# Mixture-of-experts stage of a decoder step: tokens gathered for four experts at once, and down rows kept in another order

## The chip, the cores and the metric

The kernel runs on one core of one Trainium2 chip. The metric is the device time of one execution in microseconds (us), as the median of several runs. Before the change it is 1179.06 us (three runs, 1178.21 to 1182.37).

## The reference, cut to what matters

The kernel computes one inference step of a two-layer decoder for 264 tokens (256 prompt, 8 sample) of width 1024 in float32. Layer 0 has a gated-MLP token mixer, layer 1 block-sparse attention; each ends with the mixture of experts that the change touches. A router picks one group of four experts per token and the best two experts in it; each of the 16 experts is a gated MLP of inner width 512:

```python
gates = jnp.sum(jax.nn.one_hot(e_ids, N_EXPERTS, dtype=jnp.float32) * w_top[..., None], axis=-2).astype(x.dtype)
y = jnp.zeros_like(x)
for e in range(N_EXPERTS):
    he = jax.nn.silu(h @ w_gate[e]) * (h @ w_up[e])
    y = y + gates[..., e:e + 1] * (he @ w_down[e])
return y
```

## The kernel before

The 16 experts are worked through as 8 pairs (`NPAIR`), in both layers by the same code. An expert gets up to 64 of the 264 tokens (`CAP`); a pair has 128 slots. The token rows `hr` lie in three tiles of 128, 128 and 8 tokens. For pair i (L1001 to L1041 on TensorE):

- **gate and up** (L1013): products of `hg`, the pair's gathered tokens, with the pair's weights, 512 columns each. The two experts use the left and right 64 columns of the array side by side. Gate goes to bank 2, up to bank 3.
- **scatter** of pair i-1 (L994): eight products, one for each eighth j of the model width, of the weights `dr[:, j:D:KT]` (every eighth element of a row) with `sT`, the transposed gate-weighted one-hot matrix, 264 columns. VectorE adds each to `xT` (L1454, `y_added`).
- **heT** (L1022): four transposes of `he`, the activated inner values, copied to SBUF by ScalarE (L639).
- **gather** for pair i+1 (L927): for each of the eighths k and the three token tiles a product of `hr` with the one-hot matrix `hot`, 128 columns: 24 matmuls into banks 0 and 1. ScalarE copies bank 0 into `hg` (L619, `hg_lo`), VectorE bank 1 (L1405, `hg_hi`). The gather of pair 0 stands ahead of the loop.
- **sT** (L1030): three transposes of `ghot` (made from `hot` by GpSimd, L530), copied by VectorE (L1466).
- **down** (L1041): products of `heT` with the down weights into banks 4 and 5; ScalarE (L644) and VectorE (L1473) copy them into `dr` during the next pair's gate product.

`hot` for a pair is made by VectorE (L1399). A float32 matmul is two passes in the trace, each with its own load of the stationary operand, and rows count passes: 48 for a gather, 16 for a scatter, 64 for gate and up, 32 for down.

The order on each engine is written by hand and kept by semaphores. TensorE's loop body holds an odd pair and then an even one (pairs 1 and 2, 3 and 4, 5 and 6); pairs 0 and 7 stand outside it. The weights come through eight ring slots of 2 MiB. One expert's gate, up or down matrix fills a slot, so a pair needs six loads, 12.58 MB in all. SyncE issues them in one order (`load_pair`, L431): gate of pair i once the gate product of pair i-2 is done, up of pair i once the up product of i-1 is done (`up_out`), down of pair i once the down product of i-1 is done (`down_out`). Gate weights have two pairs of slots in turn, up and down one each. So while pair i runs, the ring gets down(i), gate(i+1) and up(i+1), in that order, up(i+1) not before the up product of pair i has ended. TensorE waits for both experts' weights ahead of each of the three products (`arrived`).

## Time and profile before

| | us |
|---|---|
| median of three runs | 1179.06 |
| lowest, highest | 1178.21, 1182.37 |
| span of the profiled execution | 1183.5 |
| TensorE busy in it | 1068.1 |
| expert stage of layer 0, first gather to last scatter | 267 to 552 |
| the same of layer 1 | 892 to 1177 |

A profile shows one execution, here 4.4 us longer than the median. A matmul is pipelined: its recorded duration is longer than the distance to the next, so the cost of a row of matmuls is its length in the chain of work divided by their count. The chain of work is followed back from the last instruction to what released each one. Times of a stretch are given from the start of the span.

### The profile page before, as it was taken

The page shows a single profiled execution, that of the slowest core. Times are in us where ns is not written, and L with a number is a line of the kernel's source. Part 1 is how long each engine was busy: PE and PEld are TensorE (multiplying, and loading weights), DVE is VectorE, ACT ScalarE, POOL GpSimd, SP SyncE. Part 2 cuts the span into 40 slices and gives each one's busy share as a digit, 9 for nine tenths or more (in the row PEclk, how much of TensorE's full clock was granted, in tenths as well). Part 3 has the DMA queues.
Part 4 walks back from the last instruction along what each step waited for, and adds up shares of the span by engine and source line. Part 5 has one row for each costly group of instructions (what it writes and reads, how often), then busy time and mean ns, then how long its engine had stood idle before and what let it go on. Part 6 is the DMA issues. An engine that isn't in the chain of part 4 may idle for free.

```text
span 1183.5 us, 14135 instructions
## 1 busy us (share of the span) xinstructions
PE 1068.1 (90%) x5078; PEld 686.2 (58%) x5078; DVE 408.0 (34%) x1753; ACT 145.3 (12%) x322; POOL 35.8 (3%) x56
## 2 busy tenths in 40 slices
PE   6599999989999999998999957574989999999997
PEld 4488889965455555445776734233765455554444
DVE  2034440031112121204676699987031122112113
ACT  1001001021000000002121211111121000000001
POOL 0100000010000000000000000000010000000000
PEclk9799999999999999998999967777998999999999
DMA  9802536054868998889234499999731858988881
GB/s 378 302 9 72 178 127 284 1 226 173 320 248 356 383 400 354 353 348 416 116 142 179 158 353 408 408 408 416 305 143 65 356 212 366 417 355 355 351 350 50
DMA packets 57999, 320.68 MB, mean 271 GB/s; under 512 B 6186, under 2 KB 7594, under 8 KB 47306
## 3 DMA queue, kind: packets, MB, share of 16 engines
q1 hardware_dynamic: 52880, 312.56, 66.1%
q0 software_dynamic: 1424, 5.37, 1.3%
q10 hardware_dynamic: 3634, 1.98, 0.6%
q8 instruction: 33, 0.54, 0.2%
q14 instruction: 28, 0.23, 0.1%
HBM read 315.53 MB, written 4.36 MB: 270 GB/s over the span
## 4 chain that ended last, share of the span: by engine, by line
PE 82%; DVE 10%; ACTq 3%; issue 2%; DMA 1%; SPq 1%; ACT 1%; DVEq 0%
PE bank L1013 19%; PE bank L927 11%; PE bank L1041 10%; PE bank L818 8%; PE bank L994 6%; PE bank L862 5%; PE bank L1097 5%; DVE ring L1525 4%; PE bank L1212 3%; PE bank L1250 3%; PE bank L1078 2%; PE bank L755 2%; PE bank L813 1%; DMA ring<-in_cache_k 1%; PE bank L765 1%
## 5 line engine op out<-in xcount | busy, mean ns | idle before, releaser
L1013 PE MATMUL bank<-ring,arena 128*64 128x512 f32 x1024 | 225.9, 600 | 3.2 <-DVE arena L1405 3.2
L1013 PEld LDWEIGHTS bank<-ring,arena 128*64 128x64 f32 x1024 | 76.2, 138 | 149.1 <-issue 145.6
L927 PE MATMUL bank<-arena 128*128 128x128 f32 (+1 forms) x768 | 136.6, 308 | 1.9 <-DVE xT L1454 1.9
L818 PE MATMUL bank<-arena,ring 128*128 128x264 f32 x512 | 123.4, 400 | 16.0 <-ACT arena L597 13.0
L927 PEld LDWEIGHTS bank<-arena 128*128 128x128 f32 (+1 forms) x768 | 105.1, 189 | 33.8 <-issue 5.0
L818 PEld LDWEIGHTS bank<-arena,ring 128*128 128x128 f32 x512 | 99.1, 197 | 34.4 <-ACT arena L597 13.4
L1041 PE MATMUL bank<-ring,arena 128*64 128x512 f32 x512 | 113.4, 595 | 0.3 <-issue 0.3
L1525 DVE CUSTOM_DVE_ANT_0 ring<-ring,bank 128x128 f32<-128x128 f32 x512 | 111.4, 282 | 5.2 <-DMA ring<-in_cache_k 2.2
L1460 DVE TENSOR_TENSOR arena<-arena,bank 128x512 f32<-128x512 f32 x16 | 11.0, 688 | 214.3 <-PE bank L1013 214.3
L1041 PEld LDWEIGHTS bank<-ring,arena 128*64 128x64 f32 x512 | 36.2, 137 | 63.9 <-issue 63.6
L994 PEld LDWEIGHTS bank<-arena 128*128 128x128 f32 x256 | 63.4, 333 | 15.7 <-issue 11.4
L994 PE MATMUL bank<-arena 128*128 128x264 f32 x256 | 70.3, 420 | 1.7 <-ACT arena L644 1.7
L1097 PE MATMUL bank<-arena,ring 128*128 128x264 f32 x256 | 62.8, 401 | 3.0 <-DVE arena L1279 3.0
L862 PE MATMUL bank<-arena,ring 128*128 128x264 f32 x256 | 63.5, 408 | 0.0
L862 PEld LDWEIGHTS bank<-arena,ring 128*128 128x128 f32 x256 | 61.7, 334 | 2.2 <-DVE xT L1343 2.2
L1454 DVE TENSOR_TENSOR xT<-xT,bank 128x264 f32<-128x264 f32 x128 | 55.0, 429 | 13.0 <-PE bank L994 7.8
L1405 DVE COPY arena<-bank 128x512 f32<-128x512 f32 x16 | 11.1, 692 | 137.0 <-PE bank L927 137.0
L1097 PEld LDWEIGHTS bank<-arena,ring 128*128 128x128 f32 x256 | 49.4, 197 | 14.0 <-DVE arena L1279 3.4
L1212 PE MATMUL bank<-ring,arena 128*32 128x512 f32 x256 | 43.2, 835 | 0.0
L1473 DVE COPY arena<-bank 128x512 f32<-128x512 f32 x16 | 11.1, 692 | 90.1 <-PE bank L1041 90.1
L1525 DVE DVE_READ_ACCUMULATOR2_ANT arena<- 128x1 f32 x512 | 41.8, 82 | 0.0
L1492 DVE RECIPROCAL arena<-arena 128x264 f32<-128x264 f32 x16 | 28.8, 1803 | 24.9 <-ACT arena L670 24.9
(205 smaller groups left out, 856.2 us busy)
## 6 DMA issues: line engine op xcount, KB each, us to landing
ring<-in_moe_w_gate SPq DMA_DIRECT2D x32, 2048.0 KB, 16.8
ring<-in_moe_w_up SPq DMA_DIRECT2D x32, 2048.0 KB, 14.7
ring<-in_moe_w_down SPq DMA_DIRECT2D x32, 2048.0 KB, 12.5
ring<-in_cache_k SPq DMA_DIRECT2D x64, 512.0 KB, 7.5
ring<-in_cache_v SPq DMA_DIRECT2D x64, 512.0 KB, 6.0
ring<-in_a_w_in SPq DMA_DIRECT2D x8, 2048.0 KB, 26.2
ring<-in_a_w_out SPq DMA_DIRECT2D x4, 2048.0 KB, 8.0
ring<-in_w_kv SPq DMA_DIRECT2D x4, 2048.0 KB, 24.1
```

What stands on the lines that cost most here:

```text
L818: return mm(bank[:, 0:T], slot(base + k // 2, 2)[:, k % 2, j * P:(j + 1) * P], hT[:, k, :], start=(k == 0), stop=(k == KT - 1))
L862: last = mm(PB[j % 2][:, 0:T], slot(c // 4, 4)[:, c % 4, j:D:KT], vT[:, c, :], start=(c == 0), stop=(c == CT - 1))
L927: last = mm(PB[k // 4][:, (k % 4) * P:(k % 4 + 1) * P], hr[0:n, t, k * P:(k + 1) * P], hot[0:n, t, :, :].rearrange("p e s -> p (e s)"), st ...
L994: last = mm(y_bank(i, j)[:, 0:T], dr[:, j:D:KT], sT, start=True, stop=True)
L1013: last = mm(bank[64 * e:64 * e + 64, :], hg[:, k, CAP * e:CAP * (e + 1)], slot(base + e, KT)[:, k, :], start=(k == 0), stop=(k == KT - 1))
L1041: last = mm(PB[4 + half][64 * e:64 * e + 64, :], heT[:, f, CAP * e:CAP * (e + 1)], slot(down[0] + e, FT)[:, f, 512 * half:512 * (half + 1) ...
L1097: last = mm(acc(g)[:, 0:T], w, h[:, k, :], start=(k == 0), stop=(k == KT - 1))
L1212: last = mm(PB[4][32 * q:32 * q + 32, :], pe4[:, c, g, :], W[:, v_slot + g // 4, (g % 4) * D + 512 * half:(g % 4) * D + 512 * (half + 1)], ...
L1250: last = mm(PB[j % 2][:, 0:T], slot(W_O + h // 4, 4)[:, h % 4, j:D:KT], aT[:, h, :], start=(h == 0), stop=(h == H - 1))
L1454: v.tensor_tensor(xT[:, j, :], xT[:, j, :], y_bank(i, j)[:, 0:T], ALU.add).then_inc(moe_done if isinstance(i, int) and i == NPAIR - 1 else ...
L1492: link(v.reciprocal(rsh, rmh))
L1525: last = v.tensor_tensor_reduce(kb, kb, PB[6 + half][:, i * P:(i + 1) * P], 1.0, 0.0, ALU.mult, ALU.add, sc[:, c, g, h:h + 1])
```

## The change

Four experts (two pairs) get one one-hot matrix `hot` with 256 slots, and one gather of 24 matmuls with 256 columns serves both pairs. It runs in the odd pairs only, and ahead of the loop for pairs 0 and 1. A bank of 512 values now holds two eighths k instead of four, so the gather goes in four rounds of six matmuls through banks 0 and 1; round 2 waits for the copy of round 0 (`hg_lo`), round 3 for that of round 1 (`hg_hi`). The even pair's products read the first 128 slots of `hg`, the odd pair's the second 128. GpSimd still makes `ghot` for a pair at a time, from half of `hot`. The copies into `dr` now reorder: they read the bank at every eighth element and write rows in which each j has its 128 values together, so the scatter loads `dr[:, j, :]`. `hg`, `hot` and `dr` have other places or shapes. Loads, slots and the order on SyncE are untouched.

```diff
-        hot = region(7296, 3, 2, CAP)
+        hot = region(14700, 3, 4, CAP)
-        hg = region(8328, KT, P)
+        hg = region(12600, KT, 2 * P)
-        dr = region(10888, D)
+        dr = region(10888, KT, P)
+        def rows_of(half):
+            return dr[:, :, 64 * half:64 * half + 64], PB[4 + half][:, :].rearrange("q (p k) -> q k p", k=KT)
...
-                def copy_hg(i):
-                    act.wait_ge(gather_out[l], i + 1)
-                    nc.scalar.activation(hg[:, 0:4, :], PB[0][:, :].rearrange("p (k s) -> p k s", k=4), ACT.Copy)\
-                        .then_inc(hg_lo[l], 1)
+                def copy_hg(q):
+                    for r in (0, 2):
+                        act.wait_ge(gather_out[l], 4 * q + r + 1)
+                        nc.scalar.activation(hg[:, 2 * r:2 * r + 2, :], PB[0][:, :].rearrange("p (k s) -> p k s", k=2),
+                                             ACT.Copy).then_inc(hg_lo[l], 1)
...
-                        nc.scalar.activation(dr[:, 0:512], PB[4][:, :], ACT.Copy).then_inc(dr_lo[l], 1)
+                        nc.scalar.activation(*rows_of(0), ACT.Copy).then_inc(dr_lo[l], 1)
...
-                def gather(i):
-
-                    pe.wait_ge(hot_made[l], i + 1)
-                    for k in range(KT):
-                        for t, (t0, n) in enumerate(TILES):
-                            last = mm(PB[k // 4][:, (k % 4) * P:(k % 4 + 1) * P], hr[0:n, t, k * P:(k + 1) * P],
-                                      hot[0:n, t, :, :].rearrange("p e s -> p (e s)"), start=(t == 0), stop=(t == 2))
-                    last.then_inc(gather_out[l], 1)
+                def gather(q):
+
+                    pe.wait_ge(hot_made[l], q + 1)
+                    for r in range(4):
+                        if r >= 2:
+                            pe.wait_ge((hg_lo, hg_hi)[r % 2][l], 2 * q + 1)
+                        for k in (2 * r, 2 * r + 1):
+                            for t, (t0, n) in enumerate(TILES):
+                                last = mm(PB[r % 2][:, (k % 2) * 2 * P:(k % 2 + 1) * 2 * P],
+                                          hr[0:n, t, k * P:(k + 1) * P],
+                                          hot[0:n, t, :, :].rearrange("p e s -> p (e s)"), start=(t == 0), stop=(t == 2))
+                        last.then_inc(gather_out[l], 1)
...
-                            last = mm(y_bank(i, j)[:, 0:T], dr[:, j:D:KT], sT, start=True, stop=True)
+                            last = mm(y_bank(i, j)[:, 0:T], dr[:, j, :], sT, start=True, stop=True)
...
-                        pe.wait_ge(hg_lo[l], i + 1)
-                        pe.wait_ge(hg_hi[l], i + 1)
+                        if not odd:
+                            pe.wait_ge(hg_lo[l], i + 2)
+                            pe.wait_ge(hg_hi[l], i + 2)
+                        own = CAP * 2 * odd
...
-                        if not last_pair:
-                            gather(i + 1)
+                        if odd and not last_pair:
+                            gather(nth)
...
-                        v.tensor_copy(dr[:, 512:D], PB[5][:, :]).then_inc(dr_hi[l], 1)
+                        v.tensor_copy(*rows_of(1)).then_inc(dr_hi[l], 1)
```

TensorE before, in the loop, from the end of a pair's scatter to its down product; `bank` is PSUM, `arena` the SBUF area of all small tiles, `ring` the weight slots, and REGISTER_ALU and ISA rows only prepare a wait or an address:

```order
L994 MATMUL bank<-arena 128x264
L1020 ISA
L1022 MATMUL bank<-consts,arena 128x128 x4
L924 REGISTER_ALU
L927 MATMUL bank<-arena 128x128 x24
L1030 MATMUL bank<-consts,arena 128x128 x2
L1030 MATMUL bank<-consts,arena 128x8
L1041 MATMUL bank<-ring,arena 64x512 x16
```

After, in an odd pair (the lines moved down by 14 to 16):

```order
L1036 ISA
L1038 MATMUL bank<-consts,arena 128x128 x4
L934 REGISTER_ALU
L940 MATMUL bank<-arena 128x256 x12
L937 ISA
L940 MATMUL bank<-arena 128x256 x12
L1046 MATMUL bank<-consts,arena 128x128 x2
L1046 MATMUL bank<-consts,arena 128x8
L1057 MATMUL bank<-ring,arena 64x512 x16
```

And after, in an even pair:

```order
L1008 MATMUL bank<-arena 128x264
L1034 REGISTER_ALU
L1036 ISA
L1038 MATMUL bank<-consts,arena 128x128 x4
L1046 MATMUL bank<-consts,arena 128x128 x2
L1046 MATMUL bank<-consts,arena 128x8
L1057 MATMUL bank<-ring,arena 64x512 x16
```

The 24 matmuls of a gather have left every even pair, where the transposes of `he` are now followed by three transposes and the down product; in odd pairs they are twice as wide.

ScalarE before, the loop body for one pair (silu, copy of heT, copy of bank 0, copy of the down rows):

```order
L637 ACTIVATE arena<-bank 128x512
L639 ACTIVATE arena<-bank 128x512
L618 REGISTER_ALU
L619 ACTIVATE arena<-bank 128x512
L644 ACTIVATE arena<-bank 128x512
```

After, the loop body for an even and an odd pair:

```order
L645 ACTIVATE arena<-bank 128x512
L647 ACTIVATE arena<-bank 128x512
L652 ACTIVATE arena<-bank 128x8x64
L644 REGISTER_ALU
L645 ACTIVATE arena<-bank 128x512
L647 ACTIVATE arena<-bank 128x512
L626 ISA
L627 ACTIVATE arena<-bank 128x512
L626 REGISTER_ALU
L627 ACTIVATE arena<-bank 128x512
L652 ACTIVATE arena<-bank 128x8x64
```

The two copies of bank 0 now stand together in the odd pair, and the copy of the down rows has the shape 8x64.

## Rows read from the trace of the kernel before

**Rows 1.** The page: shares of the chain that ended last, by engine and line.

```profile
PE 82%; DVE 10%; ACTq 3%; issue 2%; DMA 1%; SPq 1%; ACT 1%; DVEq 0%
```

**Rows 2.** Chain of work, pair 4: start us, length us, what, passes.

```profile
414.05 13.73 PE bank L1013 x64
427.78 4.16 PE bank L994 x16
...
432.41 0.12 issue
432.52 8.51 PE bank L927 x48
441.03 0.53 PE bank L1030 x3
441.56 7.02 PE bank L1041 x32
```

**Rows 3.** Groups by line, engine and shape: count, busy us, mean ns of one.

```profile
L818 PEld LDWEIGHTS bank<-arena,ring 128*128 128x128 f32 x512 | 99.1, 197 | 34.4 <-ACT arena L597 13.4 <-DVE arena L1279 3.8
...
L927 PEld LDWEIGHTS bank<-arena 128*128 128x128 f32 x512 | 67.6, 192 | 18.3 <-issue 4.7
...
L994 PEld LDWEIGHTS bank<-arena 128*128 128x128 f32 x256 | 63.4, 333 | 15.7 <-issue 11.4 <-ACT arena L644 3.4 <-DVE xT L1454 0.7
```

**Rows 4.** Chain of work in layer 0's token mixer, products of 264 columns.

```profile
108.37 24.92 PE bank L818 x112
...
135.01 3.76 PE bank L818 x16
```

**Rows 5.** Timeline of pair 2: start us, length us, engine, line, operation.

```profile
358.67 4.21 PE L994 MATMUL bank<-arena 128*128 128x264 f32 x16
...
359.56 3.79 DVE L1454 TENSOR_TENSOR xT<-xT,bank 128x264 f32<-128x264 f32 x8
```

**Rows 6.** Timeline of pair 0, which has no scatter.

```profile
294.53 8.41 PE L927 MATMUL bank<-arena 128*128 128x128 f32 x48
294.73 0.60 ACT L639 ACTIVATE arena<-bank 128x512 f32<-128x512 f32 x1 [7.78 <-PE bank L1022]
...
303.39 1.08 PE L1041 MATMUL bank<-ring,arena 128*64 128x512 f32 x4
```

**Rows 7.** Chain of work of pair 7, which has no gather.

```profile
517.62 13.73 PE bank L1013 x64
...
536.61 0.17 issue
536.78 7.10 PE bank L1041 x32
```

**Rows 8.** SyncE's timeline, second load of up weights: in pair 2, in pair 4.

```profile
359.20 0.38 SPq L410 DMA_DIRECT2D ring<-in_moe_w_up  x1
...
428.25 0.38 SPq L410 DMA_DIRECT2D ring<-in_moe_w_up  x1
```

**Rows 9.** The same two loads: KB and us from issue to landing.

```profile
ring<-in_moe_w_up SPq DMA_DIRECT2D x1, 2048.0 KB, 19.6
...
ring<-in_moe_w_up SPq DMA_DIRECT2D x1, 2048.0 KB, 18.4
```

**Rows 10.** Stretches: us, busy of each engine, granted clock, DMA share, GB/s.

```profile
277.00:293.00 16.00, 15.47 (x64) 5.93 (x64) 0.56 (x1) 0.60 (x1) 0.00 (x0) 0.89 0.36 132
...
379.50:414.00 34.50, 34.34 (x171) 17.96 (x168) 6.41 (x13) 2.39 (x4) 0.83 (x1) 1.00 0.89 365
...
415.00:445.00 30.00, 29.84 (x149) 16.43 (x147) 5.72 (x12) 1.79 (x3) 0.83 (x1) 1.00 1.01 412
446.00:448.00 2.00, 2.00 (x12) 0.60 (x10) 0.00 (x0) 0.00 (x0) 0.00 (x0) 1.00 0.00 0
```

**Rows 11.** Chain of work: restart of TensorE ahead of pair 0.

```profile
276.64 0.89 issue
277.53 15.66 PE bank L1013 x64
```

**Rows 12.** Timeline, copies of the down rows from their banks in pair 7.

```profile
543.90 0.60 ACT L644 ACTIVATE arena<-bank 128x512 f32<-128x512 f32 x1 [7.33 <-PE bank L1041]
543.90 0.69 DVE L1473 COPY arena<-bank 128x512 f32<-128x512 f32 x1 [6.82 <-PE bank L1041]
```

**Rows 13.** Copies with reordered writes, last ones of the kernel: ns min/median/max.

```profile
L742 ACT ACTIVATE arena<-bank x3: 1085/1112/1123, 1177.5 to 1179.3; 128x512 f32<-128x512 f32 x2, 8x512 f32<-8x512 f32 x1
L1627 DVE COPY arena<-bank x3: 1056/1068/1075, 1176.8 to 1178.6; 128x512 f32<-128x512 f32 x2, 8x512 f32<-8x512 f32 x1
```

**Rows 14.** The page: GB/s moved in the 40 slices of the span.

```profile
GB/s 378 302 9 72 178 127 284 1 226 173 320 248 356 383 400 354 353 348 416 116 142 179 158 353 408 408 408 416 305 143 65 356 212 366 417 355 355 351 350 50
```

More of the change, by code:

```diff
@@ L634, in moe, with pair @@
                 with act.Else():
-                    def pair(i, last):
+                    def pair(i, next_four):
                         act.wait_ge(gate_out[l], i + 1)
@@ L640, in pair @@
                             .then_inc(heT_made[l], 1)
-                        if not last:
-                            copy_hg(i + 1)
+                        if next_four is not None:
+                            copy_hg(next_four)
                         act.wait_ge(down_out[l], i + 1)
-                        nc.scalar.activation(dr[:, 0:512], PB[4][:, :], ACT.Copy).then_inc(dr_lo[l], 1)
-                    with act.Fori(0, NPAIR - 1) as i:
-                        pair(i, False)
-                    pair(NPAIR - 1, True)
+                        nc.scalar.activation(*rows_of(0), ACT.Copy).then_inc(dr_lo[l], 1)
+                    with act.Fori(0, NPAIR // 2 - 1) as q:
+                        pair(2 * q, None)
+                        pair(2 * q + 1, q + 1)
+                    pair(NPAIR - 2, None)
+                    pair(NPAIR - 1, None)
                 act.nop()
@@ L1012, in pair @@
                                 for e in range(2):
-                                    last = mm(bank[64 * e:64 * e + 64, :], hg[:, k, CAP * e:CAP * (e + 1)],
+                                    last = mm(bank[64 * e:64 * e + 64, :], hg[:, k, own + CAP * e:own + CAP * (e + 1)],
                                               slot(base + e, KT)[:, k, :], start=(k == 0), stop=(k == KT - 1))
@@ L1455, in add_y, with pair @@
                                 moe_done if isinstance(i, int) and i == NPAIR - 1 else y_added[l], 1)
-                    def pair(i, first, last):
+                    def pair(q, second, first=False, last=False):
+                        i = 2 * q + second
                         dve.wait_ge(silu_made[l], i + 1)
@@ L1460, in pair @@
                         v.tensor_tensor(he, sg, PB[3][:, :], ALU.mult).then_inc(he_made[l], 1)
-                        if not first:
+                        if second or not first:
                             add_y(i - 1)
-                        if not last:
-                            copy_hg(i + 1)
+                        if second and not last:
+                            copy_hg(q + 1)
                         dve.wait_ge(sT_out[l], i + 1)
                         v.tensor_copy(sT, PB[7][:, 0:T]).then_inc(sT_made[l], 1)
-                        if not last:
-                            if not isinstance(i, int) or i < NPAIR - 2:
-                                dve.wait_ge(ghot_made[l], i + 2)
-                                onehot(i + 2)
+                        if not second and not last:
+                            dve.wait_ge(ghot_made[l], i + 2)
+                            onehot(q + 1)
                         dve.wait_ge(down_out[l], i + 1)
-                        v.tensor_copy(dr[:, 512:D], PB[5][:, :]).then_inc(dr_hi[l], 1)
-                    dve.wait_ge(ghot_made[l], 1)
-                    onehot(1)
-                    pair(0, True, False)
-                    with dve.Fori(1, NPAIR - 2) as i:
-                        pair(i, False, False)
-                    pair(NPAIR - 2, False, False)
-                    pair(NPAIR - 1, False, True)
+                        v.tensor_copy(*rows_of(1)).then_inc(dr_hi[l], 1)
+                    pair(0, 0, first=True)
+                    pair(0, 1)
+                    with dve.Fori(1, NPAIR // 2 - 1) as q:
+                        pair(q, 0)
+                        pair(q, 1)
+                    pair(NPAIR // 2 - 1, 0, last=True)
+                    pair(NPAIR // 2 - 1, 1, last=True)
                     add_y(NPAIR - 1)
```

43 lines of the change are left out of this document (24 added, 19 removed).

## Prediction, made before the run

> **What bounds the kernel now.** I read the page's chain of work first: 82% of the span lies on TensorE [rows 1]. Then I took one pair of the expert stage in the chain: pair 4 starts at 414.05 and its down product ends at 448.58, so a pair takes 34.53 us: gate and up 13.73, scatter 4.16, 0.58 until the gather starts, gather 8.51, sT 0.53, down 7.02 [rows 2]. Six pairs a layer repeat this. There is no wait for weights in it. What TensorE loses inside those numbers is seen per pass. A gather pass takes 8.51/48 = 177 ns with 128 columns. Products of 264 columns take 24.92/112 = 222.5 ns [rows 4], and the 512-column products, two of which run side by side, 13.73/32 = 429 ns [rows 2]. The last two lie on a line of 0.83 ns a column, which would give 109 ns at 128 columns. The gather is above it because each pass loads 128 stationary columns, 192 ns each when recorded alone [rows 3]: it is bound by loads. The scatter takes 4.16/16 = 260 ns for 264 columns, above the 222.5; its loads take 333 ns, those of the 264-column products 197 [rows 3].
>
> The second resource is the ring. In pair 4 the weights moved at 412 GB/s for 30 us and not at all in the 2 us after 446 [rows 10]. The second up load was issued at 428.25 and landed 18.4 us later [rows 8, 9]: 32.6 us after the pair's start. The next pair needs it at 34.53 + 13.73/2 = 41.4 us, so 8.8 us are to spare. In pair 2 (started at 345.0) it was 359.20 + 19.6, 33.8 us after the start [rows 8, 9].
>
> **The change part by part**, for one layer; minus is time saved.
>
> *Wider gather.* On the line above a 256-column pass costs 215.8 ns, more than the 177 that the loads need, so the gather of two pairs takes 48 x 0.2158 = 10.36 us instead of 2 x 8.51. The other end is 3.76/16 = 235 ns, the highest rate of 264-column passes in the mixer [rows 4], or 11.28 us. I take 10.36: the long row of 112 passes has no other work at its edges. An odd pair grows by 1.85, an even one loses 8.51, and the first gather grows by 1.85. The waits between rounds cost nothing: a round lasts 2.6 us, and a copy of the round before last takes 0.60 or 0.69 us [rows 12] on an engine that is free by then.
>
> *Contiguous scatter weights.* Passes fall to 222.5 ns: 16 x (260 - 222.5) = -0.60 us in each of the seven pairs with a scatter. The bounds are 0 (VectorE's eight adds, 3.79 us long, set the pace) and -0.60. The adds last 0.43 each and 3.44 in a row, and they end just after the scatter [rows 5], so TensorE paces them; I take -0.60.
>
> *What loses its cover.* In an even pair the gather no longer hides ScalarE's copy of heT. Pair 7 shows that order now: from its start to its down product 536.78 - 517.62 = 19.16 us [rows 7]. With 7.02 for down and -0.60 an even pair would take 25.58 us, were the weights there. In pair 0 the copy runs from 294.73 to 295.33; with the 0.17 us that pair 7 shows behind it [rows 7] down starts at 295.5 instead of 303.39 [rows 6]: -7.9. An odd pair takes 34.53 - 0.60 + 1.85 = 35.78.
>
> *Reordered copies of the down rows.* They now read PSUM at every eighth element. No row has that. Below, the price is 0; the nearest row is a copy of the same size that writes at every eighth element, 1.11 us on ScalarE and 1.07 on VectorE [rows 13] against 0.60 and 0.69 [rows 12]; a gain is excluded, since the same 512 values move. I take the nearest row. In seven pairs gate and up (13.7 us) hide it, and would up to a price of 13 us. Only behind pair 7 is it open: +0.5, less about 0.2 from the shorter loads of the last scatter: +0.3 (0 to +0.5 with the other end). The Trainium skill, PSUM — Partial Sum Buffer, section Specifications (TRN2), gives PSUM 8-byte cachelines and says that a non-contiguous access pattern slows matmuls significantly; it prices no copy, and no run here shows it yet. By such a rule the two copies would be slower still, and seven of eight pairs would not feel it.
>
> *The ring, which becomes late.* An even pair of 25.58 us asks the next pair's up weights at 25.58 + 6.87 = 32.45 us after its start. They can't come sooner: up(i+1) waits for this pair's up product, and the three groups of loads queue behind each other without a gap. Landing at 32.6 plus the 0.12 us that a restart takes [rows 2] gives 32.72; in pair 2, 33.92. So the odd pair's up product starts then, whatever TensorE saves. The wait of TensorE holds up nothing else that matters: ScalarE and VectorE have only this pair's silu and product behind it. One group of 4.19 MB at 412 GB/s takes 10.2 us, so gate weights land about 10 us earlier, and the down weights 10 us later, at 42 to 43 us, needed at 25.6 + 28.8 = 54. Loads of the next round start when the odd pair ends, at 32.72 + 35.78 - 6.87 = 61.63 us. Two pairs need six groups; at the 412 GB/s of [rows 10] that is 25.2 MB in 61.1 us. It just fits, so the ring starts each even pair nearly empty, as now. Pairs 2 and 3 together take 33.92 + 28.91 = 62.83, pairs 4 and 5 61.63, against 69.06 now: -6.2 and -7.4. Pair 6 ends, for the chain, at 32.72 - 6.87 = 25.85: -8.7. Pair 7: -0.6. Behind the stage nothing is late: the next weights are asked for by progress and not by time.
>
> The sum for a layer: first gather +1.85, pair 0 -7.9, pair 1 +1.25, pairs 2 and 3 -6.2, 4 and 5 -7.4, 6 -8.7, 7 -0.6, end +0.3: **-27.4 us**. Two layers: -54.8. On the profiled execution 1183.5 - 54.8 = 1128.7; that execution stands 4.4 us above the median, so the median should be 1179.06 - 54.8 = 1124.3.
>
> **The rivals.** (a) *No wait for up weights*, because they land a little earlier: 1.5 + 0.3 + 0.3 a layer less, **1120**. (b) *The gather pass costs 235 ns*: 0.92 us in four gathers a layer, **1131.6**. (c) *Strided loads don't set the scatter's pace*, so that part does nothing. Then +0.6 in pairs 1, 3, 5 and 7, and 0.3 in 4 and 6, where the wait absorbs the rest: 3.0 a layer, **1130.4**. Against it stand 333 and 197 ns.
>
> (d) *The ring can't run without its pauses.* From the start of pair 1 to the up product of pair 7 it must bring 17 groups, 71.3 MB; my sum gives 35.78 + 62.83 + 61.63 + 32.72 = 193.0 us, or 370 GB/s. The slices of this stage in layer 1 show 350 to 356 [rows 14], but they contain the pauses. Were 355 a ceiling, it would be 200.9 us: +7.9 a layer, **1140**. Against it: 412 GB/s over 30 us [rows 10], and four slices in a row of 408 to 416 in the attention [rows 14]. The Trainium skill, SBUF — State Buffer, section The DMA setup-cost knee, puts HBM at about 358 GB/s per NeuronCore. By that the stretch would take 199.2 us and the kernel 1137; the 412 GB/s of this trace speak against it.
>
> (e) *Slower: the new waits cost the clock.* Ahead of pair 0 TensorE idles 0.89 us, and the gate and up that follow take 15.66 instead of 13.73, at a granted clock of 0.89 of the 2.4 GHz level against 1.00 in later pairs [rows 10, 11]. If each of the three waits a layer sent the odd pair to the 1.2 GHz level for the rest of it, its 28.9 us would double: 6 x 28.9 = 173, **1297**. It decides from 9.1 us lost per wait. Against it: the waits are 0.3 us long, 1.5 at most, and the one like it cost 1.9.
>
> **How the numbers follow.** Forecast 1124 (1120 to 1128, with rival a in it): 0.65. b: 0.10. c: 0.07. d: 0.10. e: 0.02. Something unnamed, mostly weights later than in the rows: 0.06. The range 1117 to 1138 holds the forecast, a to c and a milder d, and leaves out about 0.14. The measurement tells 0.5% from no change. Faster by more: 0.96; within: 0.02; slower: 0.02.
>
> **What the profile after should show.** Gather: 48 passes in 10.4 us, in odd pairs alone, with no idle time between rounds. Scatter: 16 passes in 3.6 us, loads near 190 ns. Pair 2 to 5: starts 25.9 and 35.8 us apart in turn, and a wait of TensorE for the ring in the middle of each odd pair's weights, 1.5 us in pair 3, 0.3 in 5 and 7. The DMA pause of [rows 10] is gone in even pairs. The reordered copies take 1.1 us. I am wrong if gather passes are well above 216 ns, if up weights land later than 34 us after an even pair's start, or if the granted clock falls in odd pairs.

## The result, and the profile after

The changed kernel takes **1151.77 us** (median of four runs, 1149.22 to 1154.08) against 1179.02 us for the kernel before in the same comparison (four runs, 1178.21 to 1182.37). The ratio is 0.9757, with a 95% interval of 0.9729 to 0.9785: 27.3 us less, about half of the forecast 54.8, and above the upper end of the range.

The view to begin with is the page's share of the chain that ended last, now of the kernel after. It answers to [rows 1]: TensorE still sets the end, with 79% instead of 82%.

```profile
PE 79%; DVE 12%; ACTq 3%; issue 2%; DMA 2%; ACT 1%; SPq 1%; DVEq 0%
```

The chain of work of the kernel after, over pairs 2 and 3 of layer 0 (start us, length us, what, passes). It answers to [rows 2]; L1029 is gate and up, L1008 the scatter, L1057 down, L940 the gather, L1046 sT.

```profile
343.24 13.73 PE bank L1029 x64
356.98 3.77 PE bank L1008 x16
...
362.01 7.09 PE bank L1057 x32
369.10 13.93 PE bank L1029 x64
383.03 3.77 PE bank L1008 x16
...
387.38 13.54 PE bank L940 x48
400.93 0.52 PE bank L1046 x3
401.45 7.02 PE bank L1057 x32
```

Pair 2, the even one, runs from 343.24 to 369.10: 25.86 us, where 25.58 was forecast. The scatter takes 3.77 instead of 4.16. What stands out is the gather: the forecast was 10.36 us for 48 passes, and it takes **13.54**, or 282 ns a pass instead of 216. Over eight gathers (four a layer) that is 8 x 3.18 = 25.4 us, nearly all that is missing.

The wait for up weights that the forecast put into the middle of gate and up of the odd pairs is there. The chain of work of the kernel after, in pair 7 of layer 0 and in pair 3 of layer 1, where the 64 passes fall into two pieces:

```profile
499.82 6.87 PE bank L1029 x32
506.68 1.21 issue
...
976.80 6.87 PE bank L1029 x32
983.67 1.29 issue
```

In pair 3 of layer 0 the same wait is inside the 13.93 us above (13.73 without it). The idle times of the six waits add up to 0.2 + 0.24 + 1.21 us in layer 0 (pairs 3, 5, 7) and 1.29 + 0.21 + 0.07 in layer 1: 3.2 us in the kernel. Behind a wait the second half also takes 7.09 instead of 6.87 us, so that gate and up of the six pairs together are 4.1 us longer than without waits. The forecast, which had counted the restart in, was 4.2.

Stretches of the kernel after: pair 0's gate and up, the whole of pair 2, the whole of pair 3 (us, busy of each engine with its instructions, granted clock, DMA share, GB/s). They answer to [rows 10].

```profile
279.04:294.70 15.66, 15.65 (x64) 5.86 (x64) 0.00 (x0) 0.60 (x1) 0.00 (x0) 0.89 0.39 144
...
343.20:369.10 25.90, 25.66 (x123) 11.12 (x121) 6.09 (x12) 1.79 (x3) 0.83 (x1) 1.00 0.95 392
369.10:408.50 39.40, 39.24 (x169) 19.11 (x167) 6.44 (x13) 2.99 (x5) 0.83 (x1) 1.00 0.91 381
```

The granted clock stays at 1.00 of the 2.4 GHz level through both pairs, in spite of the wait in the second, and the ring moves 392 GB/s over a whole even pair, where before it had a pause in each pair.

Issue and landing of the second up load in the kernel after, in pair 6 of layer 0 (first SyncE's timeline: start us, length us; then KB and us to landing, as in [rows 8, 9]):

```profile
488.16 0.38 SPq L414 DMA_DIRECT2D ring<-in_moe_w_up  x1
```

```profile
ring<-in_moe_w_up SPq DMA_DIRECT2D x1, 2048.0 KB, 19.6
```

It landed 488.16 + 19.6 - 473.96 = 33.8 us after the pair's start; the one of pair 2, in the same two views, 357.44 + 18.4 - 343.24 = 32.6. Both values were there in the kernel before, in other pairs. The landing at 507.76 is followed by TensorE's second half at 507.89. In the kernel after, the second up load lands 32.6, 32.9 and 33.8 us after the start of pairs 2, 4 and 6 in layer 0, and 33.9, 32.6 and 32.7 in layer 1. Behind the two late ones TensorE is idle for 1.2 to 1.3 us, behind the others for 0.24 at most.

Pair 0 in the chain of work of the kernel after, against [rows 6]: ScalarE's copy of heT (L647) now stands on the chain, and down starts 0.14 us behind it.

```profile
279.04 15.66 PE bank L1029 x64
...
296.24 0.61 ACT arena L647
296.85 0.14 issue
296.98 7.09 PE bank L1057 x32
```

Pair 0 ends at 296.98 + 7.09 = 304.07, 25.03 us after its start; before, pair 0 took 277.53 to 310.48, 32.95 us. That is -7.92, as forecast.

**Where the rest was lost**, seen in the load engine. The timeline of weight loads in the kernel after, inside a gather (start us, length us, what, count, idle time before it):

```profile
327.20 0.73 PEld L940 LDWEIGHTS bank<-arena 128*128 128x128 f32 x4 [0.33 <-issue]
328.27 0.29 PEld L940 LDWEIGHTS bank<-arena 8*128 8x128 f32 x2 [0.33 <-issue]
328.89 0.73 PEld L940 LDWEIGHTS bank<-arena 128*128 128x128 f32 x4 [0.33 <-issue]
```

For each eighth k the gather has two tiles of 128 tokens (four loads) and one of 8 tokens (two loads). From 327.20 to 328.89 are 1.69 us for six passes; eight of these are the 13.5 us. Inside a group of four the loads follow each other every 0.18 us. At each change between 128 rows and 8 rows of stationary operand, in either direction, the load engine stands idle for 0.33 us. And the loads alone, by line and shape, of the kernel after (count, busy us, mean ns of one), against [rows 3]:

```profile
L1008 PEld LDWEIGHTS bank<-arena 128*128 128x128 f32 x256 | 46.8, 190 | 22.6 <-issue 11.4 <-ACT arena L652 3.4 <-DVE xT L1472 1.0
...
L940 PEld LDWEIGHTS bank<-arena 128*128 128x128 f32 x256 | 44.3, 193 | 24.5 <-issue 20.9
...
L940 PEld LDWEIGHTS bank<-arena 8*128 8x128 f32 x128 | 18.7, 182 | 21.3 <-issue 21.3
```

The scatter's loads took 333 ns in [rows 3] and take 190 now. In the gathers, 8 x 13.6 = 109 us, the load engine is idle for 24.5 + 21.3 us. That led to the theory that the experiments test: **the gather pays some 0.2 us at each change of the number of rows**, whatever its width, and the 177 ns a pass of the kernel before were not the pace of its loads. There are 16 changes in a gather's tiles: 15 between its first and its last pass, and one behind it, since it ends with 8 rows and sT begins with 128.

The copies of the down rows, with their reads at every eighth element, in the kernel after (ns min/median/max, of all 16):

```profile
L652 ACT ACTIVATE arena<-bank x16: 597/597/598, 304.1 to 1134.8; 128x512 f32<-128x512 f32 x16
```

```profile
L1490 DVE COPY arena<-bank x16: 691/692/693, 304.1 to 1134.8; 128x512 f32<-128x512 f32 x16
```

They take what they took in [rows 12], 0.60 and 0.69 us.

### The profile page after: what moved, and what is told of

Same layout as the page of the kernel before. It is cut to its first block, busy times and chain, and to the rows that moved or that the text cites. A ratio compares the mean times of both kernels' runs of the same rounds, so it can differ in the third digit from the quotient of the medians.

```text
span 1148.4 us, 13283 instructions
## 1 busy us (share of the span) xinstructions
PE 1031.8 (90%) x4694; PEld 635.9 (55%) x4694; DVE 406.1 (35%) x1745; ACT 145.4 (13%) x322; POOL 35.8 (3%) x56
## 4 chain that ended last, share of the span: by engine, by line
PE 79%; DVE 12%; ACTq 3%; issue 2%; DMA 2%; ACT 1%; SPq 1%; DVEq 0%
PE bank L1029 20%; PE bank L1057 10%; PE bank L940 9%; PE bank L828 8%; PE bank L872 5%; PE bank L1113 5%; DVE ring L1542 4%; PE bank L1008 3%; PE bank L1228 3%; PE bank L1266 3%; PE bank L1094 2%; DVE xT L1472 2%; PE bank L765 2%; PE bank L823 1%; DMA ring<-in_cache_k 1%
## 5 line engine op out<-in xcount | busy, mean ns | idle before, releaser
L1029 PE MATMUL bank<-ring,arena 128*64 128x512 f32 x1024 | 227.3, 600 | 4.5 <-issue 4.4
L1029 PEld LDWEIGHTS bank<-ring,arena 128*64 128x64 f32 x1024 | 82.2, 138 | 146.0 <-issue 146.0
L1057 PE MATMUL bank<-ring,arena 128*64 128x512 f32 x512 | 113.4, 595 | 2.1 <-issue 1.3
L940 PE MATMUL bank<-arena 128*128 128x256 f32 (+1 forms) x384 | 109.3, 415 | 1.0 <-DVE xT L1472 1.0
L940 PEld LDWEIGHTS bank<-arena 128*128 128x128 f32 (+1 forms) x384 | 63.0, 189 | 45.8 <-issue 42.3
L1057 PEld LDWEIGHTS bank<-ring,arena 128*64 128x64 f32 x512 | 39.7, 137 | 62.7 <-issue 62.6
L1008 PE MATMUL bank<-arena 128*128 128x264 f32 x256 | 63.4, 393 | 1.8 <-ACT arena L652 1.7
L1008 PEld LDWEIGHTS bank<-arena 128*128 128x128 f32 x256 | 46.8, 190 | 22.6 <-issue 11.4
L1113 PEld LDWEIGHTS bank<-arena,ring 128*128 128x128 f32 x256 | 48.5, 194 | 13.6 <-DVE arena L1295 3.4
```

What stands on the lines that cost most here:

```text
L940: last = mm(PB[r % 2][:, (k % 2) * 2 * P:(k % 2 + 1) * 2 * P], hr[0:n, t, k * P:(k + 1) * P], hot[0:n, t, :, :].rearrange("p e s -> p (e s ...
L1008: last = mm(y_bank(i, j)[:, 0:T], dr[:, j, :], sT, start=True, stop=True)
L1029: last = mm(bank[64 * e:64 * e + 64, :], hg[:, k, own + CAP * e:own + CAP * (e + 1)], slot(base + e, KT)[:, k, :], start=(k == 0), stop=(k ...
L1057: last = mm(PB[4 + half][64 * e:64 * e + 64, :], heT[:, f, CAP * e:CAP * (e + 1)], slot(down[0] + e, FT)[:, f, 512 * half:512 * (half + 1) ...
L1113: last = mm(acc(g)[:, 0:T], w, h[:, k, :], start=(k == 0), stop=(k == KT - 1))
```

## The experiments

All are on one core; each ratio is against runs of the kernel before on the same chip, whose medians were 1179.6, 1180.7 and 1181.4 us in the three groups. Names that begin with a_ are variants of the kernel after, with b_ of the kernel before.

### a_full3: the gather's third tile with 128 rows

Rows 8 to 127 of the third tile of `hot` hold zeros, since no token has a rank there, so all three tiles can be given to TensorE with 128 rows. No change of rows is left in the gather or right behind it.

```diff
-                                          hr[0:n, t, k * P:(k + 1) * P],
-                                          hot[0:n, t, :, :].rearrange("p e s -> p (e s)"), start=(t == 0), stop=(t == 2))
+                                          hr[0:P, t, k * P:(k + 1) * P],
+                                          hot[0:P, t, :, :].rearrange("p e s -> p (e s)"), start=(t == 0), stop=(t == 2))
```

> The kernel after, but the gather's third token tile is read with all 128 rows of hr and hot instead of 8 (rows 8 to 127 of hot are zero, so the sums are the same). Theory S (row switch): in the trace after, passes with the same number of rows follow each other every 0.215 us, and each change between 128-row and 8-row weights costs 0.203 us more, 16 changes a gather, 3.25 us. Then this gather takes 48 x 0.2145 = 10.3 us instead of 13.54, four gathers a layer save 26 us: about 1126 us against 1152. Theory C (the wide pass itself): 256 columns cost 282 ns a pass, for instance for the way they are written; then nothing changes, 13.5 us a gather, 1152 us.

Measured: **1123.65 us** (1122.85 to 1125.88), ratio 0.9528 (0.9498 to 0.9558). In the chain of work of a_full3, pair 3 of layer 0, its gather, and below pair 3 of layer 1:

```profile
361.48 6.87 PE bank L1029 x32
368.34 0.39 issue
...
380.18 10.62 PE bank L940 x48
390.80 0.37 PE bank L1046 x3
...
955.63 6.87 PE bank L1029 x32
962.50 1.25 issue
```

And the weight loads of a_full3 in a gather, in the same view as above:

```profile
323.97 3.86 PEld L940 LDWEIGHTS bank<-arena 128*128 128x128 f32 x18
```

These are the last eighteen loads of the gather, one every 0.214 us, without an idle stretch that the view shows. Six of them take 1.29 us, against 1.69 with two changes, so of the 0.33 us that the load engine stands idle at a change about 0.2 are lost and the rest is made up by the faster loads between. The gather falls from 13.54 to 10.62 us with more rows in it and not fewer: (13.54 - 10.62)/15 = 0.195 us for each change inside it. The 16th change shows in sT, which takes 0.37 us where the kernel after has 0.52. 10.62/48 = 221 ns a pass of 256 columns, which is the 216 of the forecast's line with 0.3 us at the edges.

### b_full3: the same in the kernel before

The same edit to the gather of 128 columns. If 128-column passes were bound by their loads, a third tile of 128 rows could not make them faster.

```diff
-                            last = mm(PB[k // 4][:, (k % 4) * P:(k % 4 + 1) * P], hr[0:n, t, k * P:(k + 1) * P],
-                                      hot[0:n, t, :, :].rearrange("p e s -> p (e s)"), start=(t == 0), stop=(t == 2))
+                            last = mm(PB[k // 4][:, (k % 4) * P:(k % 4 + 1) * P], hr[0:P, t, k * P:(k + 1) * P],
+                                      hot[0:P, t, :, :].rearrange("p e s -> p (e s)"), start=(t == 0), stop=(t == 2))
```

> The kernel before with the same edit alone: third tile read with 128 rows. Theory S: passes follow every 0.11 us, a gather takes 5.4 us instead of 8.51, 16 gathers save about 50 us: 1129 us. The theory of the prediction (the load of 128 stationary columns sets 177 ns a pass at 128 columns): nothing changes, 1179 us.

Measured: **1131.1 us** (1129.57 to 1134.36), ratio 0.9589 (0.9556 to 0.9623). The gather in the chain of work of b_full3, and its loads by shape:

```profile
352.21 5.62 PE bank L927 x48
```

```profile
L927 PEld LDWEIGHTS bank<-arena 128*128 128x128 f32 x768 | 87.8, 193 | 4.7 <-issue 4.7
```

5.62 us instead of 8.51: (8.51 - 5.62)/15 = 0.193 us a change, the same as with 256 columns. (At a change the load engine of the kernel before was idle for only 15.5/128 = 0.12 us, by its row for 8-row loads below. So that idle time marks a change, but isn't its price.) The loads are still recorded with 193 ns each, and yet a pass with its load goes by every 5620/48 = 117 ns. So the duration of a recorded load is not the distance to the next one: loads overlap each other. The 117 ns are 8 above the forecast's line. Here the load engine is busy for 87.8 of the gathers' 89.5 us, so the loads may set this pace; no run tells. Two edited lines of the old kernel are worth 48 us, nearly twice the whole change under study.

### a_snake: half as many changes

The tile order turns round for every other k, so that the 8-row tiles of two k stand side by side: 8 changes a gather instead of 16, and the same work.

```diff
-                            for t, (t0, n) in enumerate(TILES):
+                            order = (0, 1, 2) if k % 2 == 0 else (2, 1, 0)
+                            for nth_t, t in enumerate(order):
+                                n = TILES[t][1]
...
-                                          hot[0:n, t, :, :].rearrange("p e s -> p (e s)"), start=(t == 0), stop=(t == 2))
+                                          hot[0:n, t, :, :].rearrange("p e s -> p (e s)"), start=(nth_t == 0), stop=(nth_t == 2))
```

> The kernel after, with the order of the token tiles turned round for every odd eighth k (2, 1, 0 instead of 0, 1, 2), so that two 8-row tiles stand together and the changes of row count fall from 16 to 8 a gather. Work and sizes are the same. Theory S: a gather takes 13.54 - 8 x 0.203 = 11.9 us, the kernel 1152 - 13 = 1139 us. Theory C: 13.5 us, 1152 us.

Measured: 1137.23 us (1135.91 to 1140.51), ratio 0.9639 (0.9605 to 0.9674). The gather and sT in its chain, and the loads on the timeline:

```profile
450.27 12.18 PE bank L942 x48
462.45 0.37 PE bank L1048 x3
```

```profile
452.38 1.59 PEld L942 LDWEIGHTS bank<-arena 128*128 128x128 f32 x8 [0.33 <-issue]
454.30 0.72 PEld L942 LDWEIGHTS bank<-arena 8*128 8x128 f32 x4 [0.33 <-issue]
```

All eight changes lie inside the gather, which now ends with 128 rows: (12.18 - 10.62)/8 = 0.195 us a change, as with fifteen, and sT takes 0.37 us. The cost goes with the number of changes and not with the number of short tiles, which is the same as in the kernel after.

### a_rows64: is it the smallness of the tile?

The third tile gets 64 rows instead of 8.

```diff
-                                          hr[0:n, t, k * P:(k + 1) * P],
-                                          hot[0:n, t, :, :].rearrange("p e s -> p (e s)"), start=(t == 0), stop=(t == 2))
+                                          hr[0:max(n, 64), t, k * P:(k + 1) * P],
+                                          hot[0:max(n, 64), t, :, :].rearrange("p e s -> p (e s)"), start=(t == 0), stop=(t == 2))
```

> The kernel after, third tile read with 64 rows instead of 8 (rows 8 to 63 of hot are zero). Theory S, if any change of the row count costs: gather 13.5 us, 1152 us as after. If only a very small tile costs: gather near 10.3 us, 1126 us. Theory C: 13.5 us.

Measured: 1153.2 us (1152.11 to 1154.48), ratio 0.9776 (0.9746 to 0.9805), the time of the kernel after. The gather in its chain, and the loads of the third tile by shape:

```profile
388.84 13.56 PE bank L940 x48
```

```profile
L940 PEld LDWEIGHTS bank<-arena 64*128 64x128 f32 x128 | 18.8, 184 | 21.3 <-issue 21.3
```

13.56 us, 0.196 a change: 64 rows cost what 8 rows cost. It is the change of the number of rows that costs, not how few they are. `hr` and `hot` always change their rows together, so whether the stationary or the moving operand matters is not shown.

### b_rows and b_full3_rows: the change's parts in the kernel before

b_rows makes only the second part of the change, the order of the down rows; b_full3_rows adds the 128-row third tile to it, still with one narrow gather a pair. The diff is that of b_rows, with `rows_of` as in the change; b_full3_rows has b_full3's as well.

```diff
-        dr = region(10888, D)
+        dr = region(10888, KT, P)
...
-                        nc.scalar.activation(dr[:, 0:512], PB[4][:, :], ACT.Copy).then_inc(dr_lo[l], 1)
+                        nc.scalar.activation(*rows_of(0), ACT.Copy).then_inc(dr_lo[l], 1)
...
-                            last = mm(y_bank(i, j)[:, 0:T], dr[:, j:D:KT], sT, start=True, stop=True)
+                            last = mm(y_bank(i, j)[:, 0:T], dr[:, j, :], sT, start=True, stop=True)
...
-                        v.tensor_copy(dr[:, 512:D], PB[5][:, :]).then_inc(dr_hi[l], 1)
+                        v.tensor_copy(*rows_of(1)).then_inc(dr_hi[l], 1)
```

> The kernel before with the down rows part alone (reordered copies, contiguous loads of the scatter). The trace after shows a scatter of 3.77 instead of 4.16 us and copies of unchanged length (0.60 and 0.69 us): 14 x 0.39 plus about 0.3 behind each layer's last pair, 6 us: 1173 us. If the reordered reads cost something in this place or the scatter is paced by VectorE's adds: 1176 to 1179.

> The kernel before with two edits: the third token tile read with 128 rows, and the down rows stored in the order of the scatter's loads; the gather stays 128 columns wide and one a pair. Theory S: this has everything of the change that counts but the wide gather, and no changes of row count. Gather 5.6 us a pair, scatter 3.8. From the 1131 us of the narrow gather with 128 rows, 14 scatters save 0.4 us each: 1125.5 us, within 0.3% of the wide gather with 128 rows (1123.7). If widening itself had been worth what the prediction gave it, this kernel would stay 20 us or more above that one.

Measured for b_rows: 1172.77 us (1170.29 to 1174.85), ratio 0.9938 (0.991 to 0.9965). For b_full3_rows: 1127.56 us (1123.02 to 1128.18), ratio 0.9547 (0.9525 to 0.957). The scatter in the chain of work of b_rows, then scatter and gather in that of b_full3_rows:

```profile
357.99 3.77 PE bank L998 x16
```

```profile
347.28 3.77 PE bank L998 x16
...
351.64 5.62 PE bank L931 x48
```

The order of the down rows alone is worth 0.39 us in each of 14 scatters, 5.5 us, and in the traces another 0.40 and 1.01 us behind the last pairs of the two layers, 6.9 in all. The medians differ by 8.0, with an interval on the ratio that reaches from 4 to 11 us, which holds both. And b_full3_rows can't be told from a_full3 by its ratio (0.9547 against 0.9528, intervals that overlap): once the changes of rows are gone, one wide gather of 10.62 us stands against two narrow ones of 2 x 5.62 = 11.24, 0.62 us for two pairs. Against it stand the copy of heT that loses its cover and the waits for up weights: pairs 2 and 3 of a_full3 take 62.57 us, two pairs of b_full3_rows 2 x 31.10 = 62.20. Over both expert stages the traces have 511.2 and 511.5 us. Of its 511.2, a_full3 idles 3.1 in waits for up weights and b_full3_rows none, so the ring takes back most of what the wide gather could still gain; b_full3_rows moves 404 GB/s over four whole pairs. **Widening pays almost only because it halves the number of changes.**

### a_norows: the change without the order of the down rows

```diff
-        dr = region(10888, KT, P)
+        dr = region(10888, D)
...
-                            last = mm(y_bank(i, j)[:, 0:T], dr[:, j, :], sT, start=True, stop=True)
+                            last = mm(y_bank(i, j)[:, 0:T], dr[:, j:D:KT], sT, start=True, stop=True)
```

(The two copies are as before, too.)

> The kernel after with the down rows part undone: wide gather alone, 8-row third tile. Theory: scatter back at 4.16 us, but in pairs 2, 4 and 6 the longer even pair only eats the wait for the ring, so undoing costs 0.39 x 4 + 0.2 a layer and up to 0.39 x 3 less the waits, about 4 to 6 us: 1156 to 1158 us. Together with the down rows part alone this shows whether the two parts add up.

Measured: 1155.43 us (1154.2 to 1158.48), ratio 0.9789 (0.9767 to 0.9811), 3.7 us above the kernel after by the medians, a little under the 4 to 6 expected. The two intervals overlap, so the size is uncertain. Pair 3 of layer 1 in its chain shows one reason why it is less than the 6.9 us of b_rows: the slower scatter of the even pair comes out of the wait for up weights, 0.95 us where the kernel after has 1.29.

```profile
982.63 6.87 PE bank L1029 x32
989.50 0.95 issue
```

### a_full3_lessdown and a_full3_less1: is it the ring?

Is it the transfers that make TensorE wait in the odd pairs? a_full3_lessdown is a_full3 with only three of four row groups of each down matrix loaded, so that a pair brings 11.5 MB instead of 12.58. It leaves out a quarter of the down weights. a_full3_less1 leaves them out in layer 1 alone.

```diff
-                        sp.dma_start(slot(first + e, k), weights[bass.ds(2 * i + e, 1)].rearrange("e p k n -> (e p) k n"))\
-                            .then_inc(full[first + e], 16)
+                        part = slot(first + e, k)
+                        whole = weights[bass.ds(2 * i + e, 1)].rearrange("e p k n -> (e p) k n")
+                        if k == FT and layer == 1:
+                            part, whole = part[:, 0:3, :], whole[:, 0:3, :]
+                        sp.dma_start(part, whole).then_inc(full[first + e], 16)
```

(a_full3_lessdown has the condition without `layer == 1`.)

> The kernel after with the third tile read with 128 rows, and with only three quarters of each down matrix loaded (rows f = 3 are left out, so the products use what lay in the slot). That takes 1 MB of 12.6 MB a pair off the ring. Theory R (an odd pair's up product waits for the ring, which needs 32.6 us from the start of an even pair): up weights land 2.5 us sooner, the waits of 0.2 to 1.3 us in the middle of pairs 3, 5 and 7 vanish, about 1.5 us a layer, 3 us in all against the same kernel with full loads: 1120.5 us. If the waits come from something else they stay, and the time is 1123.7.

Measured: 1754.32 us, ratio 1.488. This time says nothing about the ring. The costliest group of this run's page, with 27% of the chain that ended last, is of a line that a_full3 doesn't run at all:

```profile
L971 PE MATMUL bank<-arena,ring 128*128 128x264 f32 x2048 | 472.6, 394 | 92.8 <-DMA ring<-in_moe_w_down 92.8
```

That is the branch for an expert with more than 64 tokens, which works through all tokens for every expert. It runs from 871 us on, so layer 0's changed output seems to have changed the routing of layer 1. Layer 0 itself still ran the usual branch, and its trace does speak: gate and up of pairs 3, 5 and 7 take 13.73, 13.73 and 13.75 us in one piece, where a_full3 idles 0.39, 0.13 and 1.06 us. A lesson for experiments: where control flow depends on data, leave out data only behind the last decision.

> The kernel after with the third tile read with 128 rows, and in layer 1 alone only three quarters of each down matrix loaded (rows f = 3 left out; nothing routes tokens after layer 1, so the path taken is the same). Layer 0 is unchanged. Theory R (the ring is late for the up product of odd pairs): the same kernel with full loads waits 1.25 us in the middle of pair 3's weights in layer 1, 0.12 and 0.16 in pairs 5 and 7. With 1 MB less a pair the up weights land about 2.5 us earlier and all three waits are gone, -1.5 us: 1122 us; layer 0 keeps waits of up to 1.2 us. If the waits are not the ring's, layer 1 keeps them.

Measured: 1124.65 us (1122.24 to 1127.03), ratio 0.9521 (0.9479 to 0.9564): in the total nothing can be told, since 1.5 us were at stake. In the trace it can. The chain of work of a_full3_less1, pair 7 of layer 0 (weights complete) and pair 3 of layer 1 (fewer down weights):

```profile
488.50 6.87 PE bank L1032 x32
495.37 0.88 issue
...
961.59 13.73 PE bank L1032 x64
```

In layer 0 there are still waits (0.21, 0.17, 0.88 us in pairs 3, 5, 7). In layer 1 the 64 passes of pair 3, which had 1.25 us of wait in a_full3, are in one piece, and so they are in every pair of that layer. The second up load of pairs 2, 4 and 6 lands there 15.6 to 16.9 us after its issue, against 18.4 to 19.7 in the same layer of a_full3. The waits are waits for the ring.

### a_full3_fill: is TensorE's work in the even pair worth anything?

If up weights are late in the odd pair, work put into the even pair should cost nothing up to the length of the wait. This is a_full3 with eight filler passes ahead of sT in even pairs.

```diff
+                        if not odd and not first:
+                            keep_clock(4)
```

> The kernel after with the third tile read with 128 rows, and four matmuls of 128 columns (8 passes, 0.9 us of TensorE) that nothing uses, added to pairs 2, 4 and 6 of each layer ahead of the sT transposes. Theory R: the up weights of pairs 3, 5 and 7 land no later for it, so each wait shrinks by what was added and the pairs grow only by the rest: where the wait was 1 us or more, nothing is lost; of 5.4 us added some 2.5 are absorbed: 1126.5 us. If the waits are not the ring's, they stay and all is added: 1129 us.

Measured: 1128.44 us (1124.26 to 1130.36), ratio 0.9557 (0.9511 to 0.9604); its span of 1125.3 us is 4.2 above that of a_full3. The chain of work, end of pair 2 and start of pair 3 in layer 1 (the filler is L884):

```profile
950.83 1.16 PE bank L884 x8
...
959.37 6.87 PE bank L1029 x32
966.24 0.71 issue
966.95 7.09 PE bank L1029 x32
```

The wait shrinks from 1.25 to 0.71 us, and the up product of the odd pair starts 34.14 us after the even pair's start in layer 1, 33.97 without the filler. An even pair takes 26.56 us with the filler, 25.86 without (0.70, since the filler covers part of the wait for the copy of heT). Of these 0.70 us 0.17 show here and the rest was free.

The other five places are less clean, because the time from issue to landing changes by about 1 us from run to run. In layer 0 the second up load of pair 2 took 19.6 us instead of 18.8, and the wait in pair 3 grew from 0.39 to 0.49; that of pair 6 took 18.5 instead of 19.5, and the wait of 1.06 us in pair 7 is gone. Where the wait had been 0.12 to 0.16 us it is gone, too. Over pairs 2 to 7 of both layers the filler makes the even pairs 6 x 0.70 = 4.2 us longer and the whole 2.0 us longer, so about half was absorbed, in line with a product that is pinned by the landing only where a wait is left. The median does not show it: 1128.44 us is nearer to the 1129 of the rival than to the 1126.5 expected, and the spans differ by 2.2 us more than the pairs do, mostly ahead of layer 1's expert stage, where nothing was changed.

## Why the prediction was half right

**The step that failed** is this one: "The gather is above it because each pass loads 128 stationary columns, 192 ns each when recorded alone: it is bound by loads." From it followed that a 256-column pass, being longer than a load, would run at the line's 215.8 ns. The line was right: 117 and 221 ns were measured at 128 and 256 columns in gathers with no change of rows (109 and 216 forecast). The explanation of the 68 ns above it, 177 against 109, was wrong. Nearly all of it was not a floor under the pass, which a longer pass would have swallowed, but an addition, 15 changes x 0.195 us spread over 48 passes, 61 ns each. Added to the line it gives (216 + 68) x 48 = 13.6 us, against 13.54 measured. The upper bound of the forecast, 235 ns a pass, came from products whose tiles all have 128 rows and could not contain it. In the Trainium skill, TensorE: Matmul & The Clock Gate, section "Step-by-step: what each phase is for", says of a load that timing goes by its columns and that the row count does not matter. By that rule the three tiles would differ in nothing. Loads of 8, 64 and 128 rows indeed take 182, 184 and 193 ns here, but a change of the count costs 0.19 to 0.20 us more, and the rule doesn't have that.

Was it visible beforehand? In part. A pass went by every 177 ns, less than the 192 of its own load, and the 512 loads of 192 ns in [rows 3] add up to 98 us but kept the engine busy for only 67.6: loads overlapped each other, so 192 ns was no floor. The 16 gathers of the kernel before take 16 x 8.51 = 136 us. [rows 3] has its 512 loads of 128 rows, busy for 67.6 us; the row beside it in the same view of the kernel before, which the prediction leaves out, has the 256 loads of 8 rows:

```profile
L927 PEld LDWEIGHTS bank<-arena 8*128 8x128 f32 x256 | 37.5, 183 | 15.5 <-issue 0.2
```

Together 105 us of 136: a load engine that is the bound isn't idle for almost a quarter of the time. The row would have spoken against a floor, though not told what the addition hangs on.

With the miss of 3.18 us a gather put in, the forecast's own steps give, for layer 0, in us:

| step | forecast | with +3.18 a gather | measured |
|---|---|---|---|
| first gather, to gate of pair 0 | +1.85 | +5.0 | +4.35 (14.74 for 10.39) |
| pair 0 | -7.9 | -7.9 | -7.92 |
| pair 1 | +1.25 | +4.4 | +4.65 (39.17 for 34.52) |
| pairs 2 and 3 | -6.2 | -3.0 | -3.82 (65.23 for 69.05) |
| pairs 4 and 5 | -7.4 | -4.2 | -3.56 (65.49 for 69.05) |
| pair 6 | -8.7 | -8.7 | -8.66 (25.86 for 34.52) |
| pair 7 | -0.6 | -0.6 | +1.03 (27.29 for 26.26) |
| end | +0.3 | +0.3 | -0.40 (9.53 for 9.93) |
| layer 0 | -27.4 | -14.7 | -14.33 |

(The end is counted up to the first VectorE instruction of the next stage.) Layer 1 is shorter by 15.0. The two stages give -29.3, which is -54.8 + 25.4 = -29.4. That they meet this closely is partly luck: in layer 0 pair 7 is 1.6 us above the corrected forecast, pairs 2 and 3 are 0.8 and the end is 0.7 below it. The spans differ by 35.1, but 5.8 of it lie outside the expert stages, and the medians differ by 27.3. It is partly luck, too, that a_full3 comes out at the forecast's 1124: its gathers stay 0.3 us above 10.36, its end is better, and 3.3 us come from pair 0's clock (last section), which the forecast didn't have.

Point by point:

- **What loses its cover** was right: an even pair took 25.86 us (25.58 forecast), pair 0 lost 7.92.
- **The scatter** gained 0.39 and not 0.60 us: the pass was taken to fall to the 222.5 ns of a row of 112 passes, but a row of only 16 has its ends in it. 3.77/16 = 235 ns is what 16 passes of 264 columns take in [rows 4] too (3.76); that row was at hand. The strided loads did set the pace, so rival c is out.
- **The reordered copies** cost nothing, where 1.1 us was taken from [rows 13]. The price there goes with writing at every eighth element, and reading so has none. The end behind pair 7, forecast at +0.3, became 0.40 us shorter. The rule of the Trainium skill, PSUM — Partial Sum Buffer, section Specifications (TRN2), named in the prediction, speaks of matmuls slowed by non-contiguous access to PSUM. Carried over to copies it does not hold here: they take 0.597 and 0.692 us. Of matmuls no run here says anything.
- **The ring** came out as forecast in its mechanism and its size: 4.1 us lost against 4.2, and no waits with lighter transfers in a_full3_less1. So rival a, no wait, is out. Which pairs land after 32.6 and which after 33.8 us is not fixed to the pair: pair 2 had 33.8 before, now pair 6 has it. Pair 7's +1.03 is that wait of 1.21 with its restart, 1.41, less the 0.39 of the scatter. What makes a load land 1.2 us later was not settled.
- **Rival b**, 235 ns a pass, is met by no run: 282 with changes of rows, 221 without.
- **Rival d**, a ceiling of 355 GB/s, is out: 392 and 381 GB/s over whole pairs.
- **Rival e**, the clock: 1.00 through all the odd pairs that wait. It is out for waits of up to 1.3 us. Its premise was weak, too. Ahead of pair 0 the kernel before idled not 0.89 us but 1.61 (275.92 to 277.53; [rows 11] shows only the last part), and b_full3 idled 2.32 us there (271.72 to 274.04) and took 13.97 us for gate and up, with the granted clock at 1.00.
- The range ended at 1138 because the gather's price was bounded by two rows of the wrong kind, and only 0.06 stood for something unnamed.

## What to carry to other kernels

A mean per pass above the line of its neighbours can be a floor or an addition, and the two part as soon as the pass grows: look at single passes and loads, and at whether the engine called the bound is ever idle, before working out another size. Where a ragged last tile is part of a row of matmuls, give it the full number of rows if the rest is zero, or order the tiles so that the row count changes seldom; here that is worth 48 us in the old kernel and 28 in the new, and the change itself 27. **The fastest version is a_full3, 1123.65 us**, 4.7% below the kernel before; b_full3_rows, much simpler, is 0.2% behind it, which these runs can't tell apart.

## What the runs showed of the hardware

- A change of the row count of the operands between consecutive fp32 passes costs 0.19 to 0.20 us: by 15 changes in the kernel before, the kernel after and a_rows64, by 8 in a_snake, at 128 and 256 columns, for 8 rows as for 64.
- 128-column fp32 loads recorded with 193 ns each follow each other every 117 ns (b_full3).
- PSUM reads at every eighth fp32 element cost ScalarE and VectorE nothing (597 and 692 ns for 128x512), where strided SBUF writes made the same copies 1.11 and 1.07 us [rows 13].
- Pair 0's gate and up, behind a wait for the gather's last copy, took 15.66 us at a granted clock of 0.89 in layer 0 of both kernels, and 15.67 and 15.55 in layer 1. In the kernel before the clock was at 1.00 during the wait, fell to 0.50 (the 1.2 GHz level) from 279 to 281 us, and was back at 1.00 from 283 on. In the variants gate and up took either as long or 13.97 us at 1.00. The stretch of a_full3 shows the latter:

```profile
276.19:290.16 13.97, 13.95 (x64) 5.38 (x64) 0.00 (x0) 0.60 (x1) 0.00 (x0) 1.00 0.44 161
```

With all tiles at 128 rows it was 13.97 at each of the 11 such places in six traces (two layers in five, one in a_full3_lessdown). With changes of rows it was 15.55 to 15.67 at 6 of 12. So some 3.3 us of the 28 between the kernel after and a_full3 are of this kind, besides 8 x 2.9 = 23.5 of gathers. Since a_snake and a_rows64, which have changes of rows, were at 13.97 in both layers, the changes alone don't decide it, and the length of the wait doesn't either (2.32 us in b_full3, 1.61 in the kernel before). The cause stays open.
